# A decoder layer on eight cores: the product of turned outputs and gate on GpSimd, and three reorderings behind attention

### What is the reference?

```python
h = rmsnorm(x, g_norm)
qa, ka, va, za, qb, kb, vb, fb, zb, ga, gb = split(h @ w_in)
oa = moba_attention(rope(qa), rope(ka), va)      # own 256-key block and the best 3 past ones
ya = (oa * silu(za)) @ w_branch_a
ob = fox_attention(qb, kb, vb, log_sigmoid(fb + b_f))   # causal, with a decay
yb = (ob * silu(zb)) @ w_branch_b
mixed = sigmoid(ga) * ya + sigmoid(gb) * yb
x = x + mixed @ w_out
x = x + (p @ w_ple_up) * sigmoid(rmsnorm(x, g_ple) @ w_ple_gate)
return rmsnorm(x, g_final)
```

### What was edited?

The product of `T` is made by GpSimd and signalled by `p_gt` (it was `v_gt` of VectorE). It stands 16 steps behind the tile's last step on odd cores and 12 on even ones (it was 10). The load of `mxt[1]` is issued by ScalarE ahead of the last store to `MT_s` (it was behind). For chunk 0, ScalarE and VectorE copy the turned `h2T` ahead of the squares and additions of chunk 1 (it was behind three of the four). A square root of one column follows the last sigmoid.

```diff
-                    turn_due.append((n + 10, o))
+                    turn_due.append((n + (16 if self.odd else 12), o))
...
     def scalar_program(e, P, B):
...
         for n in range(16):
             e.wait_ge(p_mix, nt * (n + 1))
+            if n == 15:
+                e.wait_ge(v_ta, units)
+                stores_done(e, d_mts, 14)
+                e.dma_start(out=mxt[1][:, 0:14, :], in_=MT_s[1][:, 0:14, :]).then_inc(d_mxt[1], 16)
             e.dma_start(out=MT_s[0:no, :, n, :].rearrange("t p k -> p t k"),
                         in_=mix[n % 2][:, 0:no * 128].rearrange("p (t k) -> p t k", k=128)).then_inc(d_mts[n % 2], 16)
-        e.wait_ge(v_ta, units)
-        stores_done(e, d_mts, 14)
-        e.dma_start(out=mxt[1][:, 0:14, :], in_=MT_s[1][:, 0:14, :]).then_inc(d_mxt[1], 16)
...
             if t + 1 < no:
-                for b in range(3):
-                    square2(t + 1, b)
                 if t == 0:
                     e.wait_ge(pe_h2T, 1)
                     e.activation(out=h2T[:, 0:8, :], in_=ps[4][:].bitcast(BF16).rearrange("p (c t) -> p c t", t=128),
                                  func=AF.Copy).then_inc(a_h2T, 1)
-                square2(t + 1, 3)
+                for b in range(4):
+                    square2(t + 1, b)
...
                 e.activation(out=sig[s % 2], in_=ps[4 + 2 * (b % 2)][:], func=AF.Sigmoid).then_inc(a_sig, 1)
+                if t == no - 1 and b == 3:
+                    e.activation(out=warm[:], in_=ones32[:, 0:1], func=AF.Sqrt)
...
     def vector_program(e, P, B):
...
-            elif kind == "T":
-                o = it[1]
-                i, t = P.qtiles[o]
-                w = P.width(t)
-                q = local(P, t)
-                e.wait_ge(v_z, P.zcount["Z", i, t, 0])
-                e.wait_ge(d_ot[o % 2], 16 * (o // 2 + 1))
-                e.tensor_tensor(out=B.GT[o % 2][:, 0:w], in0=B.GT[o % 2][:, 0:w],
-                                in1=B.ZS[i % 2][:, q:q + w], op=ALU.mult).then_inc(v_gt, 1)
...
             if t + 1 < no:
-                add_out(t + 1, 0)
-                add_out(t + 1, 1)
-                add_out(t + 1, 2)
                 if t == 0:
                     e.wait_ge(pe_h2T, 2)
                     e.wait_ge(p_mix, 16 * nt)
                     e.tensor_copy(out=h2T[:, 8:16, :],
                                   in_=ps[5][:].bitcast(BF16).rearrange("p (c t) -> p c t", t=128)).then_inc(v_h2T, 1)
+                add_out(t + 1, 0)
+                add_out(t + 1, 1)
+                add_out(t + 1, 2)
                 add_out(t + 1, 3)
...
     def gpsimd_program(e, P, B):
...
+            elif kind == "T":
+                o = it[1]
+                i, t = P.qtiles[o]
+                w = P.width(t)
+                q = local(P, t)
+                e.wait_ge(v_z, P.zcount["Z", i, t, 0])
+                e.wait_ge(d_ot[o % 2], 16 * (o // 2 + 1))
+                e.tensor_tensor(out=B.GT[o % 2][:, 0:w], in0=B.GT[o % 2][:, 0:w],
+                                in1=B.ZS[i % 2][:, q:q + w], op=ALU.mult).then_inc(p_gt, 1)
```

More of the change, by code:

```diff
@@ L906, in build_program @@
     v_On = sem("v_On")
-    v_gt = sem("v_gt")
+    p_gt = sem("p_gt")
     v_kb = sem("v_kb")
@@ L1185, in sync_program @@
                 w = P.width(t)
-                e.wait_ge(v_gt, o + 1)
+                e.wait_ge(p_gt, o + 1)
                 e.dma_start(out=GT_s[:, head_piece(i), local(P, t):local(P, t) + w],
@@ L1603, in scalar_program @@
                     e.wait_ge(pe_PV, 15 * len(P.steps) // 16)
-                    e.wait_ge(v_gt, 15 * P.nt)
+                    e.wait_ge(p_gt, 15 * P.nt)
                     stores_done(e, d_gt, (8 if P.odd else 4) * P.nt)
@@ L1610, in scalar_program @@
                     e.wait_ge(pe_PV, len(P.steps))
-                    e.wait_ge(v_gt, 16 * P.nt)
+                    e.wait_ge(p_gt, 16 * P.nt)
                     stores_done(e, d_gt, 12 * P.nt)
@@ L1824, in vector_program @@
                     if a >= 2:
-                        e.wait_ge(v_gt, P.nt * (a - 1))
+                        e.wait_ge(p_gt, P.nt * (a - 1))
                     e.scalar_tensor_tensor(out=B.ZS[a % 2][:, q:q + w], in0=B.tz[x % 2][:, 0:w], scalar=1.0, in1=pk[:, 0:w],
```

### What did one profiled run look like?

How to read it: one execution, slowest core, us unless ns; L and a number is a source line. 1 busy time by engine, 2 the same in 40 slices (tenths; PEclk the granted TensorE clock), 3 DMA queues, 4 the chain that set the end, 5 groups by cost and what they waited for, 6 DMA issues and landing times.

```text
span 2916.2 us, 64468 instructions; the slowest of 8 cores (2849.6 to 2916.2 us)
## 1 busy us (share of the span) xinstructions
PE 2827.8 (97%) x19082; PEld 1596.9 (55%) x19082; DVE 1659.4 (57%) x3434; ACT 1383.4 (47%) x2589; POOL 411.7 (14%) x529
## 2 busy tenths in 40 slices
PE   5999999999999999999999999999999999999998
PEld 2444444446666666666556666656666555444443
DVE  5745444525777667777876776577574244333333
ACT  3433211015777777777666655655666300133333
POOL 0000000000000010000121111112121133222222
PEclk9999999999999999999999999999999999999999
DMA  7575543544434543435355665676666676733332
GB/s 205 173 197 148 129 115 103 123 108 94 81 87 100 109 92 81 85 82 115 74 124 125 133 129 130 131 133 131 136 139 149 180 213 203 248 127 104 113 109 89
DMA packets 270256, 374.98 MB, mean 129 GB/s; under 512 B 97472, under 2 KB 219328, under 8 KB 261824
## 3 DMA queue, kind: packets, MB, share of 16 engines
q1 hardware_dynamic: 213520, 260.15, 30.5%
q0 software_dynamic: 26432, 94.29, 19.5%
q10 hardware_dynamic: 29968, 16.32, 2.1%
HBM read 380.95 MB, written 97.12 MB: 164 GB/s over the span
## 4 chain that ended last, share of the span: by engine, by line
PE 87%; DVE 5%; DMA 4%; issue 2%; ACT 1%; DVEq 0%; SPq 0%; POOL 0%; ACTq 0%; POOLq 0%
PE ps L1342 35%; PE ps L1339 14%; PE ps L1389 10%; PE ps L1367 9%; PE ps L1430 6%; PE ps L1479 6%; PE ps L1440 6%; DMA arena<-arena 1%; DVE arena L1768 1%; DMA arena<-MK_s 1%; DVE arena L1782 1%; PE ps L1489 1%; DVE arena L1892 1%; DMA arena<-MT_s 1%; DVE arena L1872 0%
## 5 line engine op out<-in xcount | busy, mean ns | idle before, releaser
L1342 PE MATMUL ps<-arena 128*128 128x384 bf16 (+1 forms) x6400 | 1417.8, 346 | 2.2 <-DMA arena<-w_main 2.0
L1342 PEld LDWEIGHTS ps<-arena 128*128 128x128 bf16 x6400 | 622.5, 98 | 408.4 <-issue 12.5
L1636 ACT ACTIVATE arena<-arena 128x384 bf16<-128x384 f32 (+3 forms) x880 | 531.9, 620 | 225.6 <-DVE arena L1872 194.0
L1389 PEld LDWEIGHTS ps<-arena 128*128 128x128 bf16 x5408 | 444.7, 98 | 332.9 <-issue 51.4
L1389 PE MATMUL ps<-arena 128*128 128x129 bf16 x5408 | 596.5, 221 | 21.2 <-DVE arena L1892 16.0
L1367 PE MATMUL ps<-arena 128*128 128x384 bf16 (+3 forms) x1760 | 581.7, 331 | 9.9 <-DVE arena L1872 9.2
L1640 ACT ACTIVATE arena<-ps 128x384 bf16<-128x384 f32 (+3 forms) x880 | 437.5, 498 | 322.3 <-PE ps L1367 320.5
L1872 DVE TENSOR_TENSOR arena<-ps,arena 128x384 f32<-128x384 f32 (+3 forms) x880 | 489.0, 566 | 161.4 <-PE ps L1367 153.9
L1339 PE MATMUL ps<-arena 128*128 128x512 bf16 x2048 | 493.9, 382 | 10.2 <-DVE arena L1782 9.9
L1892 DVE TENSOR_TENSOR arena<-arena 128x384 bf16<-128x384 bf16 (+2 forms) x832 | 341.5, 426 | 215.2 <-ACT arena L1640 198.2
L1339 PEld LDWEIGHTS ps<-arena 128*128 128x128 bf16 x2048 | 200.7, 98 | 213.9 <-issue 22.7
(11 more groups left out here) (114 smaller groups left out, 1662.1 us busy)
## 6 DMA issues: line engine op xcount, KB each, us to landing
arena<-w_main POOLq DMA_DIRECT2D x96, 512.0 KB, 6.5
arena<-MK_s SPq DMA_DIRECT2D x80, 384.0 KB, 5.7
arena<-V_s SPq DMA_DIRECT2D x16, 1032.0 KB, 6.6
arena<-w_v POOLq DMA_DIRECT2D x32, 512.0 KB, 9.7
arena<-x_T SPq DMA_DIRECT2D x16, 1024.0 KB, 8.8
arena<-x_tok SPq DMA_DIRECT2D x13, 1024.0 KB, 5.5
arena<-x_T SPq DMA_DIRECT2D x16, 768.0 KB, 6.4
out<-arena SPq DMA_DIRECT2D x12, 1024.0 KB, 3.9
```

Of the source, the lines that this page charges most:

```text
L1342: ins = e.matmul(pk[:, 0:w], lhsT=B.wk[P.wk[gk, a] % 3][:, c, :], rhs=B.hT[t][:, c, :], start=(c == 0), stop=(c == NCH - 1))
L1389: ins = e.matmul(ps[b][:, col:col + 129], lhsT=B.PT[n % 6][:, j * 128:(j + 1) * 128], rhs=B.V[par][:, kt, :], start=(kt == 0 and j == j0), ...
L1636: e.activation(out=B.PT[n % 6][:, c_lo:w], in_=B.Sp[n % 3][:, c_lo:w], func=AF.Exp, bias=B.ccol[:, i, kt:kt + 1], scale=1.0).then_inc(a_P, 1)
```

### What were the times without the change?

| | |
|---|---|
| time, median of 3 | 2914.17 us (2913.73 to 2915.49) |
| profiled execution, own time / span of its slowest core (core 5) | 2917.96 / 2916.2 us |
| spans of the odd cores | 2907.3, 2912.2, 2916.2, 2912.8 us |
| spans of the even cores | 2849.6, 2854.5, 2860.2, 2855.6 us |
| mean granted TensorE clock, all cores | 0.991 to 0.994 |
| busy on core 5: PE / DVE / ACT / POOL | 2827.8 / 1659.4 / 1383.4 / 411.7 us |
| product of `T` on DVE (L1920), 128x384 bf16, x48 | 17.4 us busy, 363 ns each |
| the same, 128x512, x16 | 7.4 us busy |
| addition on POOL (L2146), 128x384 f32 to bf16, x48 | 47.8 us busy, 995 ns each |

### Did it help?

New time over old: 0.998, so close to no change.

| | before | changed |
|---|---|---|
| time, median of 13 executions each, on one chip | 2916.16 us | 2911.70 us |
| lowest | 2913.73 us | 2908.86 us |
| ratio, 95% interval | | 0.998, 0.9972 to 0.9988 |
| profiled execution: own time / span of core 5 | 2917.96 / 2916.2 us | 2911.76 / 2910.2 us |
| busy on core 5: PE / DVE / POOL | 2827.8 / 1659.4 / 411.7 us | 2828.4 / 1666.1 / 477.0 us |

The kernel became faster by 0.2%: 0.998 of 2914.17 us is 2908.3 us, 5.8 us less, where 14.5 us were forecast. On a second chip the same two kernels gave 0.9983 (0.9972 to 0.9995). Some executions are disturbed on one half of the chip, so wherever this text gives a mean over executions, it is of the spans of the odd cores, with the pairs left out whose granted clock was under 0.985.

A forecast was written before the change was run, and what follows sets the result against it. The prediction took the odd cores to set the end, with TensorE busy 97% of the span. It summed 9 + 2 + 5 + 0.6 - 2 to about 14.5 us, so 2914.2 goes to 2900 us, range 2893 to 2909.

The forecast's parts named there:

- The two waits behind the turning DMA go: Heads: with the product on GpSimd and later, TensorE's waits of 6.1 and 3.2 us should go, 9 us.
- The 64 products that leave VectorE free 2 us more: Heads: 64 products (25 us busy) leaving VectorE should cut the rest of TensorE's waits on it by 2 us.
- A product on GpSimd holds up a VectorE operation: Heads: a GpSimd product near 1 us can hold up a VectorE operation, a cost of 2 us over 64.
- the strongest way to the other side: GpSimd, held or slowing VectorE 0.8 us per product, costs TensorE 17 us, ending near 2919 us; chance of slower 0.04.
- The wait is gone once the product is out of VectorE: Heads: VectorE's in-order wait for the transposing DMA should go with the product on GpSimd and later, within the 9 us.
- The rows of mixed tile 1 land in time: Behind the last branch product: loaded ahead of the last store, the rows should land in time, saving 5 us.
- The last root: At the end: its 1.3 us table load moves behind the last sigmoid but delays a square, 0.6 us net gain.

### Why the forecast of 2900 us was wrong

The direction was right, the size was not: 14.5 us forecast, 5.8 measured (ratio 0.998, interval 0.9972 to 0.9988). **The main cause: the products on GpSimd, at their late place, lengthened VectorE's masks by as much as VectorE was relieved of, and this put about 4 us of new short waits on TensorE, where the forecast had put relief and cost together at nothing. The waits on the turning DMA had been worth 7 us and not 9, so the heads gave 0 to 3 us and not 9.** Shown by: with GpSimd's work on these tiles doubled and nothing else touched, the odd cores took 5.2 us more and the whole gain was gone (2914.5 against 2909.3 us, and 2914.0 before). With the product back on VectorE in its late place they took 2906.2 us, 7.6 under before where the changed kernel stood 4.7 under; the ratios of the whole times, 0.9987 and 0.9983, do not show this second difference.

Step by step:

- *The two waits behind the turning DMA go, 9 us.* They went: on core 5 the 6.1 us at 1951 us and the 3.2 us at 1468 us are not in the new trace. But 9 us was read from one trace of the slowest core. On the four odd cores of that trace the wait near 1951 us was 1.0, 5.2, 6.1 and 6.0 us, and it depends on when a transfer lands: the longest took 10.0 to 15.2 us by core. The mean of all that went there is about 7 us.
- *The 64 products that leave VectorE free 2 us more.* They freed nothing: 24.8 us of products left and 23.8 us of longer masks came; VectorE was busy for 1666.1 us after 1659.4.
- *A product on GpSimd holds up a VectorE operation: 2 us over the 64.* With the term before it, this is the part of the sum that was mis-sized most: the two were put at nothing net and came to about 4 us of waits. The mechanism had been named, as part of the strongest way to the other side. The product ran 950 ns, and 128x384 masks that overlapped it took 939 instead of 357 ns. The waits of TensorE of under 1.3 us each in the heads rose from 9.6 to 13.9 us on the mean of the odd cores, most of it behind the 128x128 masks: 1.7 us before, 5.7 changed, 7.2 with GpSimd's work doubled. Engine and place make this together: with the late product on VectorE these mask waits were 3.1 us, and with the product on GpSimd at its old, early place 1.6 us, although the masks were stretched there too (430 ns on the mean, 434 in the changed kernel and 405 before).
- *The wait is gone once the product is out of VectorE.* Not wholly, which the forecast did not weigh: with the product on GpSimd at the early place VectorE waited for no turned tile, but 5 us longer for loads of masks (12.9 to 18.2 us on the mean of the odd cores), and the kernel stood 3.1 us under before.
- *The rows of mixed tile 1 land in time: 5 us.* They did, and it was worth more: 6.2 us on the mean of the odd cores up to the first gate matmul. The wait itself was 3.8 to 5.3 us by core, and on core 5 it had also left a lower clock for the next 48 matmuls (12.54 against 10.52 us).
- *Not foreseen:* work that comes 6 us earlier needs the gate weights 6 us earlier, and three quarters of them are issued only when the last store of mixed rows has landed (15.6 us). TensorE waited 1.5 to 2.9 us for them by core, and the stretch of the gate matmuls grew from 353.7 to 356.1 us. With one quarter issued ahead of that wait the stretch was 353.9 us and the kernel stood at 0.9972 of before. The sum of the forecast had 5 us for this part, and 0.6 for the last root; the kernel with the edits behind the heads alone gave 3.4.
- *The last root: 0.6 us net.* 0.9 us by the trace, 14.8 to 13.9 from the last embedding matmul to the end.

Whole: heads 0 to 3, part behind them 3.4 to 4.7, against 9 and 5.6. What stays open is the split within the heads to better than 1 us: one trace of the unchanged heads differs from another by as much (1616.9 and 1615.1 us, both with the product on VectorE 10 steps behind). Open as well is whether the early or the late place is better for a product on GpSimd, since the traces have the same 1615.9 us of heads with the early place and 1614.7 to 1616.7 with the late one.

On the cause of the stretching: the addition with one input in PSUM kept its 556 ns, while masks, with both inputs in SBUF, were held. One mask that takes 0.36 us alone began 0.03 us behind a GpSimd addition of 0.99 us and ended 0.22 us after it. The Trainium skill, SBUF — State Buffer, "Who interferes with whom", states this as a rule: "A DVE instruction with two SBUF inputs contends with a GpSimd instruction that reads SBUF". This case's trace agrees, with 939 against 357 ns for the masks and 556 ns in both kernels for the addition.

### What carries over to other kernels?

Before work is moved from VectorE to GpSimd, ask what VectorE runs beside it: if those are instructions with two inputs in SBUF, expect them to take back what is freed. Here 64 products of about 1 us on GpSimd lengthened them by 23.8 us, and 24.8 us had been freed. What really helped in the heads was to take a wait for a DMA out of the in-order engine, and standing the product later does most of that without another engine. It also matters where the moved instruction falls: beside others of its engine that stretch the same masks, the delays added up before VectorE had caught up. Read a wait that hangs on a DMA's landing on all cores, not on the slowest alone. And when a wait is taken out, look at what is issued behind the same event further on: the next load comes due earlier by as much.

### What did the runs show of the hardware?

- A wait of 5.3 us of TensorE cost 7.3: the granted clock was 0.73 in the idle stretch and 0.81 in the 11 us behind it, a mixture of the full 2.4 GHz and of 1.2 GHz, and 1.00 in the same work without the wait (core 5).
- A bf16 mask of 128x384 on VectorE took 357 ns with nothing computing on GpSimd, 646 ns overlapped by another computing instruction there, and 939 ns overlapped by a product of two bf16 tiles (means of 500, 96 and 36 masks of core 5).
- The same small transposing DMA landed 2.3 to 15.2 us after issue, median 4.3, on core 5 before. Its longest there in the changed kernel was 9.4 us in one trace and 14.0 in another.
